# A hybrid decoder step on one core: VectorE merges first in the output projection, and the memory rows are turned and split between its blocks

## The diff under test

In the output projection VectorE's turn begins with merge and add of the mLSTM half, then merge and add of the attention half, and then the split of block j+2 (in turn 0 too). TensorE turns groups 0 and 1 of the memory rows behind block 2 and groups 2 and 3 behind block 3, through banks 6 and 7 only, group 2 and 3 after the copies of groups 0 and 1 (`mem_taken`). VectorE copies them in its turns 3 and 4, ScalarE makes the highs behind the square of block 4, VectorE the lows in its turns 5 and 6. The load of the memory rows moves ahead of the weights of block 3. Two meetings fall away. Between the projection and the memory blocks TensorE has a wait for the last `ml_half_taken`.

```diff
--- before.py
+++ after.py
@@ -1471,7 +1471,9 @@
                 if j == 3:
                     sp.wait_ge(wo_turned, DB // 2)
                 sp.dma_start(XT[:, j, :], XT_DRAM[:, j * N:(j + 1) * N]).then_inc(xt_back[j // 4], 16)
-            proj_load(sp, w, 8, NB["out"], start=2)
+            proj_load(sp, w, 3, NB["out"], start=2)
+            mem_load(sp)
+            proj_load(sp, w, 8, NB["out"], start=3)
 
         def out_tensor_halves(pe):
 
@@ -1495,6 +1497,8 @@
                 if j:
                     pe.wait_ge(z_taken, n0 + j)
                 products(1, (xhi, xlo), NP, CHUNKS, (lambda k: None) if j else att_first, (n0 + j) % 2, 0).then_inc(z_ready, 1)
+                if j in (2, 3):
+                    mem_turn_tensor(pe, (2 * j - 4, 2 * j - 3))
 
         def out_scalar_halves(act):
             for k in range(NP):
@@ -1514,7 +1518,6 @@
                 low(dve, cat, xhi, xlo, k, N, G_ATT, J["att"][2])
             dve.wait_ge(rnorm_ready, J["ml"][1] + 1)
             for j in range(KB):
-                split_at(dve, n0 + j + 2 if j + 2 < KB else NB["mk"] + j + 2 - KB) if j else None
                 dve.wait_ge(ml_half_ready, j + 1)
                 for c, (t0, w) in enumerate(CHUNKS):
                     last = nc.vector.tensor_tensor(out_part[:, 0, t0:t0 + w], PS[:, c, 0:w], nr_ml[:, t0:t0 + w], ALU.mult)
@@ -1524,13 +1527,18 @@
                 dve.wait_ge(ml_half_taken, j + 1)
                 chain(nc.vector.tensor_tensor(XT[:, j], XT[:, j], out_part[:, 0], ALU.add))
                 if j == 0:
-                    split_at(dve, n0 + 2)
                     dve.wait_ge(rnorm_ready, J["att"][1] + 1)
                 dve.wait_ge(z_ready, n0 + j + 1)
                 for c, (t0, w) in enumerate(CHUNKS):
                     last = nc.vector.tensor_tensor(out_part[:, 1, t0:t0 + w], PS[:, 3 + c, 0:w], nr[:, t0:t0 + w], ALU.mult)
                 chain(last)
                 nc.vector.tensor_tensor(XT[:, j], XT[:, j], out_part[:, 1], ALU.add).then_inc(z_taken, 1)
+                split_at(dve, n0 + j + 2 if j + 2 < KB else NB["mk"] + j + 2 - KB)
+                if j in (3, 4):
+                    mem_turn_vector(dve, (2 * j - 6, 2 * j - 5))
+                if j in (5, 6):
+                    for k in range(4 * j - 20, 4 * j - 16):
+                        low(dve, mem_T, mhi, mlo, k, NMEM, G_MEM, J["mem"][2])
                 if j:
                     add_square(dve, nacc, j - 1, N, J["cross"][0])
 
@@ -1551,19 +1559,24 @@
             sp.wait_ge(n_low, J["att"][2] + NP)
             sp.dma_start(mem_tok[:, :, :], A["mem_prompt"][0].rearrange("(t p) d -> p t d", p=P)).then_inc(mem_landed, 16)
 
-        def mem_turn_tensor(pe):
+        mem_taken = sem("mem_taken")
+
+        def mem_turn_tensor(pe, groups):
             pe.wait_ge(mem_landed, 16)
-            for g in range(4):
+            for g in groups:
                 t, half = g // 2, g % 2
+                if g >= 2:
+                    pe.wait_ge(mem_taken, g - 1)
                 for j in range(4):
-                    mm = nc.tensor.transpose(PS[:, g, j * P:(j + 1) * P], mem_tok[:, t, (4 * half + j) * P:(4 * half + j + 1) * P], IDENT[:, :])
+                    mm = nc.tensor.transpose(PS[:, 6 + g % 2, j * P:(j + 1) * P], mem_tok[:, t, (4 * half + j) * P:(4 * half + j + 1) * P], IDENT[:, :])
                 mm.then_inc(mem_turned, 1)
 
-        def mem_turn_vector(dve):
-            for g in range(4):
+        def mem_turn_vector(dve, groups):
+            for g in groups:
                 t, half = g // 2, g % 2
                 dve.wait_ge(mem_turned, g + 1)
-                nc.vector.tensor_copy(mem_T[:, 4 * half:4 * half + 4, t * P:(t + 1) * P], PS[:, g, :].rearrange("p (j n) -> p j n", j=4))
+                nc.vector.tensor_copy(mem_T[:, 4 * half:4 * half + 4, t * P:(t + 1) * P], PS[:, 6 + g % 2, :].rearrange("p (j n) -> p j n", j=4))\
+                    .then_inc(mem_taken, 1)
 
         def mem_sums_tensor(pe):
             pe.wait_ge(sq_summed, J["mem"][0] + KB)
@@ -2062,7 +2075,7 @@
 
 
         order = ["turn", "att_proj", "kv", "ml_proj", "conv_state", "conv", "gates", "chunks", "sample",
-                 "out", "mem_turn", "mem_proj", "mkv", "cq", "cross", "xsample"]
+                 "mem_proj", "mkv", "cq", "cross", "xsample"]
         PH = {name: i + 1 for i, name in enumerate(order)}
         groups = [(n, sum(FGROUPS[:g])) for g, n in enumerate(FGROUPS)]
 
@@ -2132,7 +2145,6 @@
             state_store(sp)
             win_load(sp)
             out_loads(sp)
-            mem_load(sp)
             proj_load(sp, [w_view(A["w_ck"])], 8, NB["mk"])
             proj_load(sp, [w_view(A["w_cv"])], 8, NB["mv2"])
             proj_load(sp, [w_view(A["w_cq"])], 2, NB["cq"])
@@ -2177,9 +2189,7 @@
             c.meet()
             win_tensor(pe)
             out_tensor_halves(pe)
-            c.meet()
-            mem_turn_tensor(pe)
-            c.meet()
+            pe.wait_ge(ml_half_taken, KB)
             proj_tensor(pe, (mhi, mlo), 8, NB["mk"], MCH, before_first=lows(pe, J["mem"][2]),
                         before_second=lambda k: mem_sums_tensor(pe) if k == 6 else None)
             proj_tensor(pe, (mhi, mlo), 8, NB["mv2"], MCH)
@@ -2234,10 +2244,10 @@
             for k in range(KB):
                 act.wait_ge(z_taken, NB["out"] + k + 1)
                 square(act, XT, k, N, J["cross"][0])
-            c.meet()
-            c.meet()
-            for k in range(KB):
-                high(mem_T, mhi, k, NMEM, G_MEM)
+                if k == 4:
+                    act.wait_ge(mem_taken, 4)
+                    for i in range(KB):
+                        high(mem_T, mhi, i, NMEM, G_MEM)
             for k in range(KB):
                 square(act, mem_T, k, NMEM, J["mem"][0])
             mem_rnorm_scalar(act)
@@ -2311,11 +2321,6 @@
             att_tail_vector(dve)
             out_vector_halves(dve)
             add_square(dve, nacc, KB - 1, N, J["cross"][0])
-            c.meet()
-            mem_turn_vector(dve)
-            c.meet()
-            for k in range(KB):
-                low(dve, mem_T, mhi, mlo, k, NMEM, G_MEM, J["mem"][2])
             for k in range(KB):
                 add_square(dve, macc, k, NMEM, J["mem"][0])
             dve.wait_ge(rnorm_ready, J["mem"][1] + 1)
@@ -2361,7 +2366,7 @@
                     x_squares_pool(pool)
                 elif name == "ml_proj":
                     att_squares_pool(pool)
-                elif name == "out":
+                elif name == "mem_proj":
                     ml_squares_pool(pool)
                 elif name == "kv":
                     q_wide_pool(pool)
```

## The computation

```python
def merge_mixers(att, ml_h, mo, p, dtype):
    ...
    cat = jnp.concatenate([rmsnorm(att, p['g_attn_out']), rmsnorm(ml, p['g_mlstm_out'])], axis=-1)
    return cat @ p['w_out']

def cross_attn(hn, mem_k, mem_v, w_cq, w_co):
    ...

def prompt_layer(x, mem, p):
    ...
    h1 = x + merge_mixers(att, ml_h, mo, p, x.dtype)
    mem_n = rmsnorm(mem, p['g_mem'])
    mem_k = heads(mem_n @ p['w_ck'], N_X_HEADS)
    mem_v = heads(mem_n @ p['w_cv'], N_X_HEADS)
    h = tail(h1, mem_k, mem_v, p)
```

## Baseline

| | us |
|---|---|
| median of 3 runs | 2257.61 (2256.64 to 2257.64) |
| the profiled execution | 2258.22 |
| its span in the trace | 2256.1 |
| TensorE busy | 1997.9 (89%) |
| VectorE busy | 969.0 (43%) |
| ScalarE busy | 432.5 (19%) |
| GpSimd busy | 91.4 (4%) |
| mean granted TensorE clock | 0.944 of full speed |

### Its profile

One profiled execution on the slowest core, in us unless ns is written; L12 is line 12 of the kernel. 1 busy time (PEld: TensorE's weight loads), 2 busy tenths in 40 slices (PEclk: granted clock), 3 DMA queues, 4 the chain that ended last, 5 costly groups with the idle time before them and its releaser, 6 DMA issues.

```text
span 2256.1 us, 30064 instructions
## 1 busy us (share of the span) xinstructions
PE 1997.9 (89%) x13010; PEld 1877.3 (83%) x13010; DVE 969.0 (43%) x1668; ACT 432.5 (19%) x805; POOL 91.4 (4%) x89
## 2 busy tenths in 40 slices
PE   5998888998377697868998789899999999999997
PEld 5996658998367456768897569899999999999997
DVE  7223762246565445458224113533333433333344
ACT  2004660001321034003103320300000000000016
POOL 3000002000121020000000000000000000000000
PEclk8999999999688699889999999999999999999999
DMA  4205601110054485103303231111111111111112
GB/s 148 97 28 210 243 21 38 40 44 10 15 205 150 151 374 195 56 28 114 92 19 131 105 110 46 38 41 36 45 56 37 37 48 46 46 35 53 43 38 80
DMA packets 166005, 189.03 MB, mean 84 GB/s; under 512 B 15927, under 2 KB 153687, under 8 KB 161178
## 3 DMA queue, kind: packets, MB, share of 16 engines
q1 hardware_dynamic: 164378, 154.19, 20.9%
q10 hardware_dynamic: 1536, 33.56, 3.9%
HBM read 170.95 MB, written 50.33 MB: 98 GB/s over the span
## 4 chain that ended last, share of the span: by engine, by line
PE 49%; DVE 2%; ACT 2%; issue 1%; DMA 0%; DVEq 0%; ACTq 0%
PE psum L253 43%; PE psum L1960 2%; PE psum L1632 1%; ACT scratch L1653 1%; PE psum L1750 1%; DVE weights_lo L210 0%; DVE scratch L1690 0%; PE psum L1763 0%; DMA weights_raw<-in_w_cv_dram 0%; PE psum L1788 0%; PE psum L1621 0%; ACT wide L1812 0%; DVE weights_hi L208 0%; PE psum L1936 0%; PE psum L1581 0%
## 5 line engine op out<-in xcount | busy, mean ns | idle before, releaser
L253 PE MATMUL psum<-x_hi,weights_hi 128*128 128x384 f32 (+1 forms) x2136 | 483.1, 335 | 56.0 <-DVE x_lo L291 23.5
L253 PE MATMUL psum<-x_lo,weights_hi 128*128 128x384 f32 (+1 forms) x2328 | 521.3, 332 | 0.0
L253 PE MATMUL psum<-x_hi,weights_lo 128*128 128x384 f32 (+1 forms) x2136 | 477.5, 332 | 0.0
L208 DVE CAST weights_hi<-weights_raw 128x1024 fp32r<-128x1024 f32 (+1 forms) x138 | 92.0, 667 | 833.0 <-PE psum L253 819.4
L253 PEld LDWEIGHTS psum<-x_hi,weights_hi 128*128 128x128 f32 x2136 | 371.6, 192 | 63.0 <-issue 51.1
L253 PEld LDWEIGHTS psum<-x_lo,weights_hi 128*128 128x128 f32 x2328 | 405.2, 191 | 0.0
L253 PEld LDWEIGHTS psum<-x_hi,weights_lo 128*128 128x128 f32 x2136 | 371.2, 191 | 0.0
L210 DVE TENSOR_TENSOR weights_lo<-weights_raw,weights_hi 128x1024 fp32r<-128x1024 f32 (+1 forms) x138 | 161.7, 1172 | 4.7
L1876 ACT ACTIVATE scratch<-scratch 128x1088 f32<-128x1088 f32 x22 | 24.5, 1114 | 419.8 <-DVE scratch L1890 419.8
L253 PE MATMUL psum<-hidden_hi,weights_lo 128*128 128x384 f32 (+1 forms) x432 | 95.2, 328 | 0.0
L253 PE MATMUL psum<-hidden_hi,weights_hi 128*128 128x384 f32 (+1 forms) x432 | 95.2, 328 | 0.0
(11 more groups left out here) (341 smaller groups left out, 2423.7 us busy)
## 6 DMA issues: line engine op xcount, KB each, us to landing
weights_raw<-in_w_in_dram SPq DMA_DIRECT2D x28, 512.0 KB, 3.7
work<-in_cache_win_k_dram SPq DMA_DIRECT2D x6, 2048.0 KB, 12.9
work<-in_cache_win_v_dram ACTq DMA_DIRECT2D x6, 2048.0 KB, 13.3
weights_raw<-in_w_gate_dram SPq DMA_DIRECT2D x22, 512.0 KB, 3.8
weights_raw<-in_w_up_dram SPq DMA_DIRECT2D x22, 512.0 KB, 3.7
weights_raw<-in_w_down_dram SPq DMA_DIRECT2D x24, 384.0 KB, 3.4
weights_work<-in_cache_mem_k_dram SPq DMA_DIRECT2D x8, 1024.0 KB, 4.9
work<-in_cache_mem_v_dram SPq DMA_DIRECT2D x8, 1024.0 KB, 11.7
```

What stands on the lines that cost most here:

```text
L208: nc.vector.tensor_copy(whi[:, w, 0:nk, :], raw[:, w, 0:nk, :]).then_inc(w_high, 1)
L253: mm = nc.tensor.matmul(PS[:, 3 * s + c, 0:n], w[:, slot, k0 + k], x[part][:, k0 + k, t0:t0 + n], start=(k == 0 and w is whi and part == 0 ...
```

## Timing with the edit

The kernel now needs 1.5% less time.

The changed kernel took 2222.6 us (median of 4 runs, 2221.58 to 2224.32), the kernel before 2257.62 (4 runs). The ratio is 0.9845, 95% interval 0.9828 to 0.9863. The forecast was 2224.2 in a range of 2217 to 2233. The span of the profiled execution went from 2256.1 to 2220.5 us.

A forecast was written before the change was run, and what follows sets the result against it. TensorE was taken to bound the kernel, so only its idle or low-clock time could be won: 22.4 us in the projection's blocks and 11.1 behind them, 33.4 in all, giving 2224.2 us, range 2217 to 2233.

The forecast's parts named there:

- Merge first: Output projection: merging the mLSTM half before the split ends TensorE's waits and their clock loss in six blocks, 33.3 us less.
- The new wait: Behind block 3, TensorE stands 5.4 us before group 2's transposes, waiting for VectorE's copy of group 0.
- The transposes: 16 transposes on TensorE's path at 0.225 us each: 1.8 us behind block 2 and 1.8 behind block 3.
- The clock behind the wait: Behind TensorE's one new stall in the blocks, the lower clock costs 1.95 us, the mean of the old stalls.
- Behind the last block: From the projection's last boundary to the third memory block's split: 14.2 us instead of 25.27, 11.1 us less.
- The sum: Whole change: 22.4 us in the projection's blocks and 11.1 behind them, 33.4 us less (unrounded).
- Copies, lows, highs and SyncE's queue at nothing: In the projection's blocks, VectorE's and ScalarE's added work and the earlier memory-row load cost nothing.
- the clock falling behind both groups: Rival: the clock falls behind both groups of transposes, 6.0 us in place of 1.95, so 2228 us; 15%.
- the copy is no wait: Rival: TensorE's stall before group 2 lies in time something else takes, or the clock stays up; 2217 to 2222 us; 7%.
- VectorE reaches the mLSTM half no sooner: Rival: in the projection TensorE waits as now and only the later hole closes, 2246 us, or no change; 3%.
- The slower case: Rival: without pauses TensorE is held at its lower clock through the projection; 25 us slower, 2282 us; 3%.
- The second hole: Rival: the gap behind the projection closes only in part, 3 to 9 of 11.1 us come back; 2227 to 2233; 12%.

The follow-up runs named there:

- the first experiment: Kernel before the change with only the split of block j+2 moved behind the attention merge, memory rows still turned behind the projection: 2221.28 us, ratio 0.9849.
- the second experiment: Changed kernel with the split put back ahead of the merges, so only the turning between blocks remains: 2253.09 us, ratio 0.9986 against the kernel before.
- the early copy: Changed kernel with VectorE's copies of the turned memory rows moved right behind the mLSTM add: 2215.75 us, ratio 0.9825 against the kernel before.
- the fourfold transposes: Changed kernel with copies moved behind the mLSTM add and each memory-row transpose made four times into the same place: 2220.76 us, ratio 0.9846 against the kernel before.

## Looking back

### Why the prediction was right, point by point

- *Merge first*: right in mechanism and size. 33.3 us were forecast for it, and the first experiment has 105.33 - 72.00 = 33.33 in the blocks. About 1.2 of it hang on the one long block of the trace before (18.53 us, the others 17.27 to 17.64), which the second experiment, in the old order, doesn't have (17.25). That the stall would have no successor is shown by its window at clock 1.00.
- *The new wait*: right in place, cause and size, 5.4 forecast and 5.47 measured, ended by the named copy.
- *The transposes*: mis-sized, the one wrong term in the blocks. The working took 0.225 us each, 3.6 for all, from a row whose own clock was 0.53, without asking whether it would be so in the blocks. At the full clock they take 0.11. The first eight cost 0.86 between boundaries instead of 1.8, the second eight 1.59.
- *The clock behind the wait*: right in size. 1.19 us are on the matmuls (13.19 us from the first matmul of block 4, 928.95, to its end at 942.14, for 12.0), and 0.80 on the second eight transposes, 1.59 for 0.79: together 1.99, where 1.95 was taken. The working charged the lower clock twice there, once in the price of the transposes and once in the 1.95. So the six blocks take 81.11 instead of 82.95.
- *Behind the last block*: 14.2 forecast, 14.84 found. The adds of the memory squares started 0.28 us late, for ScalarE's squares (0.1 before), and the two matmuls of the memory's sum ran at a granted clock of 0.50 behind TensorE's 4.27 us of idleness (1.00 before), so that the step from the last add to the split took 3.55 instead of 3.03.
- *The sum*: 33.4 forecast for the change, 34.65 found in its stretch, 35.6 between the spans, 35.0 between the medians. The small errors pull opposite ways: the working charged 1.8 us too much in the blocks, 0.6 too little behind them, and nothing for the 0.9 behind the third split. That the median came within 1.6 us is in part luck, as the four runs alone spread over 2.7.
- *Copies, lows, highs and SyncE's queue at nothing*: borne out. TensorE had no other wait in the blocks.
- *The rivals*: the clock falling behind both groups is refuted by the early copy and by the fourfold transposes. By the rule of the Trainium skill named with it (transposes don't count as busy in the way of matmuls, "TensorE: Matmul & The Clock Gate", part 4) a low stretch could be looked for in the fourfold kernel; there is none, 1.00 over 3.5 us of transposes, and the measurement decides against the page here. That the copy is no wait is refuted by the 5.47 us, and that VectorE reaches the mLSTM half no sooner by the missing waits there. The slower case, TensorE held at its lower level without pauses, is refuted by 72 us at 1.00. The second hole did close to 10.4 of 11.1 us.
- What the prediction had in its own numbers and didn't say: it charged the turning with 1.8 + 5.4 + 1.8 + 1.95 = 10.95 us in the blocks and credited it with a part of 11.1 behind them, and 2.8 of those belong to the merge that moved. By its own terms the second part of the change lost 2.7 us. The experiments have it at 9.1 against 7.75, or 1.4 lost up to the third split, and nothing either way to the end.

### What to carry to other kernels

When an engine both frees a buffer that is wanted now and prepares one that is wanted a block later, the freeing goes first; here this one order was worth the whole gain. Work slipped between blocks can lose by one wait what it gains elsewhere: added to the merge order, the turning gained nothing that the runs show while it made TensorE wait 5.5 us, and 5.5 us without that wait. Look where in its turn the other engine does the step that is waited for, and put it in the gap where that engine idles anyway. A sum over a whole change can come out right while one of its parts gains nothing, so sum each part by itself.

### What was not expected of the hardware

Eight transposes of 128x128 in fp32 took 0.79 to 0.87 us at the full granted clock, and 1.59 at the lower one, so a duration read from one level doesn't hold at the other. 32 of them in a row, 3.5 us, left the granted clock at 1.00.
